# The second retention chunk ahead of the first attention chunk, low parts of weights in quarters, and a new order of passes, of gains and of the final norm, in an eight-core encoder layer

### What does this kernel compute?

```python
h  = rms_norm(x, norm1)
z  = h @ w_in            # columns for 4 retention heads, 8 attention heads and an indexer
# retention: scores with decay inside blocks, carried state, group norm, silu gate
# attention: indexer scores I[t,s] = sum_h w[t,h] * relu(q_idx[t,h] . k_idx[s]);
#            each query keeps its top 256 of 1024 keys (sample: 136 of 544) and attends over them
x += concat(retention, attention) @ w_out
x += square(relu(rms_norm(x, norm2) @ w_up)) @ w_down
y  = rms_norm(x, norm_final)
# prompt: 1024 frames of width 1024; sample: 32 frames with a cache of 512; d_ff 4096; all float32
```

### Which lines change?

Chunk R1 changes places with A0 in the order of chunks, so that R1's low part is shared by VectorE and GpSimd and A0's is GpSimd's alone. For A0 and Q4, GpSimd's low part is handed out as four items of two blocks each, placed between tiles. Three other changes are joined. The gain of norm1 for other tiles 2 to 6, GpSimd's before, goes to VectorE as an item of its own, and the rows of the sample follow the preparation of the tiles. The high part of a chunk is signalled in two halves, and the first full tile product of a chunk runs the 16 passes that need only the high part ahead of the 8 that need the low one. In the final norm, the first six of eight blocks are turned and squared between D13 and D14, D15's result is added in two halves, and the 4 sample rows are gained before they are turned and then scaled and stored by ScalarE.

```diff
-WEIGHTS = [("Q", 0), ("Q", 1), ("R", 0), ("tail", 0), ("Q", 2), ("Q", 3), ("A", 0), ("R", 1), ("Q", 4), ("R", 2), ("Q", 5), ("A", 1),
+WEIGHTS = [("Q", 0), ("Q", 1), ("R", 0), ("tail", 0), ("Q", 2), ("Q", 3), ("R", 1), ("A", 0), ("Q", 4), ("R", 2), ("Q", 5), ("A", 1),
            ("Q", 6), ("Q", 7), ("A", 2), ("R", 3), ("A", 3)]
 WEIGHTS += [("O", j) for j in range(4)] + [("U", j) for j in range(16)] + [("D", j) for j in range(16)]
...
-def hi_count(c):
-    return sum(b not in WHOLE for b in range(c + 1))
+def hi_count(c, half=1):
+    return 2 * sum(b not in WHOLE for b in range(c)) + half + 1
 
 
 def low_blocks(c, engine):
 
     if c in WHOLE:
         return None
-    if c > CHUNK_NO[("R", 2)] or c == CHUNK_NO[("A", 0)]:
+    if c > CHUNK_NO[("R", 2)] or c == CHUNK_NO[("R", 1)]:
         return (slice(0, KT // 2), slice(KT // 2, KT))[engine]
     return slice(0, KT) if (c <= CHUNK_NO[("tail", 0)] or c == CHUNK_NO[("R", 2)]) == (engine == 0) else None
...
 KT_LAG, ST_LAG = 3, 3
-Y_COLS = (slice(0, D - CW), slice(D - CW, D))
+Y_PARTS = (slice(0, KT - 2), slice(KT - 2, KT))
...
-GAIN_BY = {t: 0 if t == "q" else 1 for t in COLS}
+GAIN_BY = {t: 1 if t in (T_SMP, 0, 1) else 0 for t in COLS}
 RSTD = (2, 3, 10)
...
-    tl += [("prep", "q"), ("prep", T_SMP), ("rows", T_OWN), ("rows", T_MINE), ("rstd", 0)]
+    tl += [("gain", "q"), ("prep", "q"), ("prep", T_SMP), ("rows", T_OWN), ("rows", T_MINE), ("rstd", 0)]
     product(("Q", 0, T_OWN))
     product(("sm", "Q", 0))
     tl += [("prep", 0)]
     product(("Q", 1, T_OWN))
-    tl += [("prep", 1)]
+    tl += [("prep", 1), ("gain", 2)]
     split_now(CHUNK_NO[("R", 0)])
     product(("sm", "Q", 1))
-    tl += [("prep", 2)]
+    tl += [("gain", 3), ("prep", 2)]
     product(("Q", 0, T_MINE))
-    tl += [("prep", 3), ("rows", T_SMP), ("rstd", 1)]
-    tl += [("prep", 4), ("prep", 5), ("prep", 6), ("rw",)]
+    tl += [("gain", 4), ("prep", 3), ("gain", 5), ("prep", 4), ("gain", 6), ("prep", 5), ("prep", 6)]
+    tl += [("rows", T_SMP), ("rstd", 1), ("rw",)]
     split_now(CHUNK_NO[("tail", 0)])
     tile("R", 0, T_OWN)
...
-    tl.append(("split", CHUNK_NO[("A", 0)]))
+    tl.append(("split", CHUNK_NO[("R", 1)]))
     tile("R", 0, 4)
-    tl += [("qh", 2), ("low", CHUNK_NO[("A", 0)]), ("search", 1)]
+    tl += [("qh", 2), ("low", CHUNK_NO[("R", 1)]), ("search", 1)]
     tile("R", 0, 5)
     tl += [("pt", 2, 0), ("pt", 2, 1)]
     product(("Q", 3, T_MINE))
     tl.append(("qr", 3))
     later(2, ("qh", 3))
     for k in range(2):
-        later(3 + k, ("pt", 3, k))
+        later(7 + k, ("pt", 3, k))
     tile("R", 0, 6)
-    split_later(("R", 1))
+    later(1, ("split", CHUNK_NO[("A", 0)]))
+    for q in range(4):
+        later(3 + 2 * q, ("low", CHUNK_NO[("A", 0)], q))
+    chunk("R", 1)
+    later(1, ("split", CHUNK_NO[("Q", 4)]))
+    for q in range(4):
+        later(2 + 2 * q, ("low", CHUNK_NO[("Q", 4)], q))
     chunk("A", 0)
-    split_later(("Q", 4))
-    chunk("R", 1)
     split_now(CHUNK_NO[("R", 2)])
     tl.append(("select", 0))
...
-    tl += [("D", j) for j in range(16)]
-
-    tl += [("y", 0, 0), ("y", 0, 1), ("y", 1, 0), ("y", 1, 1)]
+    tl += [("D", j) for j in range(14)] + [("y", 0), ("D", 14), ("D", 15), ("y", 1)]
     return tl
...
+
+
+CHUNK_FIRST = {i[0:2]: i for i in reversed(TL) if i[0] in ("R", "A") and i[2] != T_SMP}
 
 
...
                     sp.dma_start(gfin[:, :], io["norm_final"].partition_broadcast(P)).then_inc(late_in, 16)
-                if item[0] == "y" and item[2]:
-                    kind = item[1]
-                    sp.wait_ge(y_done, kind + 1)
-                    sp.dma_start(io["y_prompt"] if kind == 0 else io["y_sample"], yo[0:M[kind], kind, :]).then_inc(y_out, 16)
+                    sp.wait_ge(y_att, len(STEP))
+                    sp.dma_start(gfc[:, :], io["norm_final_cols"]).then_inc(late_in, 16)
+                if item == ("y", 1):
+                    sp.wait_ge(y_done, 1)
+                    sp.dma_start(io["y_prompt"], yo[:, 0, :]).then_inc(y_out, 16)
             sp.wait_ge(ki_out, 32)
             for t in (T_OWN, T_SMP):
...
                         act.wait_ge(product, split_use(prev))
-                    copy(split(c)[:, 0, :, 0:w], raw(c)[:, :, 0:w]).then_inc(w_hi, 1)
+                    for half in range(2):
+                        k = slice(half * KT // 2, (half + 1) * KT // 2)
+                        copy(split(c)[:, 0, k, 0:w], raw(c)[:, k, 0:w]).then_inc(w_hi, 1)
                 elif kind == "Q":
                     _, j, t = item
...
                 elif kind == "y":
-                    _, k, late = item
-                    n, cols = 2 * k + late, Y_COLS[late]
-                    act.wait_ge(y_turned, n + 1)
-                    if n:
-                        act.wait_ge(y_ssq, n)
-                    act.activation(ysq[0:M[k], cols], y_psum(k)[:, cols], ACT.Square,
-                                   accum_out=sty[0:M[k], 4 if late else 0, k:k + 1]).then_inc(y_ssq, 1)
+                    late = item[1]
+                    cols = slice(Y_PARTS[late].start * P, Y_PARTS[late].stop * P)
+                    for k in range(2):
+                        act.wait_ge(y_turned, 3 * late + k + 1)
+                        act.activation(ysq[k][0:M[k], cols], y_psum(k)[0:M[k], cols], ACT.Square,
+                                       accum_out=sty[0:M[k], 2 * late, k:k + 1]).then_inc(y_ssq, 1)
                     if not late:
                         continue
-                    act.wait_ge(y_rec, k + 1)
-                    act.activation(sty[0:M[k], 3, k:k + 1], sty[0:M[k], 2, k:k + 1], ACT.Sqrt).then_inc(y_rstd, 1)
+                    for k in range(2):
+                        act.wait_ge(y_rec, k + 1)
+                        act.activation(sty[0:M[k], 4, k:k + 1], sty[0:M[k], 3, k:k + 1], ACT.Sqrt).then_inc(y_rstd, 1)
+                    act.wait_ge(y_rstd, 2)
+                    act.wait_ge(y_turned, 6)
+                    copy(yo[0:OWN_S, 1, :], y_psum(2)[0:OWN_S, :], sty[0:OWN_S, 4, 1:2]).then_inc(y_sample, 1)
+                    act.wait_ge(y_sample, 1)
+                    act.dma_start(io["y_sample"], yo[0:OWN_S, 1, :]).then_inc(y_out, 16)
...
-                    for i in range(k.start, k.stop):
+                    part = range(k.start, k.stop) if len(item) == 2 else range(2 * item[2], 2 * item[2] + 2)
+                    for i in part:
                         hi, lo = (split(c)[:, a, i, 0:w] for a in range(2))
                         ins = pool.tensor_tensor(lo, raw(c)[:, i, 0:w], hi.bitcast(F32), ALU.subtract)
-                    ins.then_inc(w_lo_pool, 1)
+                    if part.stop == k.stop:
+                        ins.then_inc(w_lo_pool, 1)
...
+                        if halfway is not None and (b, k) == (0, KT - 1):
+                            ins.then_inc(halfway, 1)
                 return ins
...
-            def tile_product(c, t, bank, w, paused=()):
+            def tile_product(c, t, bank, w, paused=(), first=False):
                 halves = split(c)
                 r = rows(t)
                 passes = [(a, b, k) for k in range(KT) for a, b in ((0, 0), (0, 1), (1, 0))]
+                if first:
+                    passes = [(a, 0, k) for k in range(KT) for a in range(2)] + [(0, 1, k) for k in range(KT)]
                 for q, (a, b, k) in enumerate(passes):
+                    if first and q in (0, KT):
+                        pe.wait_ge(w_hi, hi_count(c, q // KT))
+                    if q == 2 * KT or not first and q == 0:
+                        split_ready(c)
                     ins = pe.matmul(ps[0:r, bank, 0:w], tile_split(t, a, k), halves[:, b, k, 0:w],
                                     start=q == 0, stop=q == len(passes) - 1)
                     if q in paused:
...
                     x_ready(t)
-                    split_ready(c)
-                    tile_product(c, t, n % 3, CW).then_inc(product, 1)
+                    tile_product(c, t, n % 3, CW, first=True).then_inc(product, 1)
...
-                    split_ready(c)
-                    tile_product(c, t, n % 3, CW, paused=pauses(item)).then_inc(product, 1)
+                    tile_product(c, t, n % 3, CW, paused=pauses(item), first=item == CHUNK_FIRST[item[0:2]]).then_inc(product, 1)
...
                 elif kind == "y":
-                    _, k, late = item
-                    cols = Y_COLS[late]
-                    pe.wait_ge(x1_out, 3 + late)
+                    late = item[1]
+                    blocks = range(Y_PARTS[late].start, Y_PARTS[late].stop)
                     if late:
-                        pe.wait_ge(y_ssq, 2 * k + 1)
-                    for f in range(cols.start // P, cols.stop // P):
-                        ins = turn(y_psum(k)[:, f * P:(f + 1) * P], x1[:, f, QC[k]], P)
+                        pe.wait_ge(y_ssq, 2)
+                    else:
+                        pe.wait_ge(x1_out, 3)
+                    for f in blocks:
```

(97 more changed lines are left out.)

### What does the profiler show before the change?

How to read it: one execution, slowest core, us unless ns; L and a number is a source line. 1 busy time by engine, 2 the same in 40 slices (tenths; PEclk the granted TensorE clock), 3 DMA queues, 4 the chain that set the end, 5 groups by cost and what they waited for, 6 DMA issues and landing times.

```text
span 549.4 us, 10212 instructions; the slowest of 8 cores (546.2 to 549.4 us)
## 1 busy us (share of the span) xinstructions
PE 489.0 (89%) x3914; PEld 445.3 (81%) x3914; DVE 255.4 (46%) x596; ACT 216.4 (39%) x498; POOL 210.4 (38%) x350
## 2 busy tenths in 40 slices
PE   2648989979999699899889999999987999999994
PEld 1445967969899598699669879989877999999993
DVE  2385476999999936335444442125443210100002
ACT  2657566554434235544673663335432110100002
POOL 0392162999785075658527453233200000000000
PEclk9977989998999799999999999999997999999997
DMA  8985202220020400221330220161399999884001
GB/s 237 333 297 176 105 1 79 78 79 1 10 81 8 166 20 2 81 97 29 103 143 1 54 89 2 62 189 48 98 309 340 305 348 366 317 298 160 1 1 41
DMA packets 17391, 70.87 MB, mean 129 GB/s; under 512 B 3856, under 2 KB 6808, under 8 KB 10688
## 3 DMA queue, kind: packets, MB, share of 16 engines
q1 hardware_dynamic: 17344, 70.22, 38.8%
HBM read 68.44 MB, written 1.76 MB: 128 GB/s over the span
## 4 chain that ended last, share of the span: by engine, by line
PE 63%; DVE 19%; issue 5%; ACT 5%; DMA 4%; POOL 3%; SPq 1%; ACTq 0%; DVEq 0%
PE psum L1325 23%; PE psum L1314 21%; DVE mask_bias L1676 8%; DMA x_in_more<-in_xT_other 3%; PE psum L1352 3%; DVE select_state L1716 3%; PE psum L1405 3%; PE psum L1543 2%; PE psum L1510 2%; PE psum L1610 1%; PE psum L1380 1%; POOL x_in_more L1257 1%; DVE w_split L1794 1%; DMA x<-in_xT_own 1%; DVE att_pT L1905 1%
## 5 line engine op out<-in xcount | busy, mean ns | idle before, releaser
L1325 PE MATMUL psum<-w_split,x_split 128*128 128x256 f32 x1344 | 175.5, 288 | 1.0 <-ACT att_qT L1006 1.0
L1325 PEld LDWEIGHTS psum<-w_split,x_split 128*128 128x128 f32 x1344 | 166.9, 193 | 2.7 <-ACT att_qT L1006 1.5
L1006 ACT ACTIVATE z_tiles<-psum,rms 128x256 f32<-128x256 f32 (+1 forms) x64 | 30.2, 472 | 99.5 <-PE psum L1325 91.8
L831 POOL TENSOR_TENSOR rope_tmp<-z_tiles,sin 128x128 f32<-128x128 f32 (+1 forms) x64 | 30.4, 475 | 90.5 <-ACT z_tiles L1006 89.4
L1267 POOL TENSOR_TENSOR w_split<-w_raw,w_split 128x256 fp32r<-128x256 f32 x64 | 51.0, 828 | 25.4 <-ACT w_split L1006 25.0
L1314 PE MATMUL psum<-h,w_late 128*128 128x132 f32 x512 | 59.7, 279 | 0.0
L1314 PEld LDWEIGHTS psum<-h,w_late 128*128 128x128 f32 x512 | 59.1, 190 | 0.0
L1314 PE MATMUL psum<-u,w_late 128*128 128x132 f32 x512 | 57.8, 276 | 0.0
L1314 PEld LDWEIGHTS psum<-u,w_late 128*128 128x128 f32 x512 | 57.7, 190 | 0.0
L1325 PE MATMUL psum<-w_split,own_split 128*128 128x256 f32 x336 | 47.5, 302 | 11.1 <-DVE w_split L1794 11.1
L1325 PEld LDWEIGHTS psum<-w_split,own_split 128*128 128x128 f32 x336 | 45.0, 208 | 12.4 <-ACT own_z L1006 7.2
(11 more groups left out here) (239 smaller groups left out, 749.0 us busy)
## 6 DMA issues: line engine op xcount, KB each, us to landing
w_late<-in_w_chunks SPq DMA_DIRECT2D x36, 1024.0 KB, 11.0
w_raw<-in_w_chunks SPq DMA_DIRECT2D x15, 1024.0 KB, 5.6
heads_out<-in_x_other SPq DMA_DIRECT2D x4, 512.0 KB, 8.7
x_in_more<-in_xT_other SPq DMA_DIRECT2D x3, 512.0 KB, 17.6
x_rows<-in_x_other SPq DMA_DIRECT2D x3, 512.0 KB, 8.9
w_raw_more<-in_w_chunks SPq DMA_DIRECT2D x1, 1024.0 KB, 17.2
z_tiles<-in_cache_kT SPq DMA_DIRECT2D x4, 256.0 KB, 2.9
z_tiles<-in_cache_v SPq DMA_DIRECT2D x4, 256.0 KB, 2.7
```

Source lines behind the costliest of these rows:

```text
L831: chain(eng.tensor_tensor(b, exchanged(v), s, ALU.mult))
L1006: return act.activation(out, in_, ACT.Copy, scale=scale)
L1325: ins = pe.matmul(ps[0:r, bank, 0:w], tile_split(t, a, k), halves[:, b, k, 0:w], start=q == 0, stop=q == len(passes) - 1)
```

### How long did it take before?

| what | us |
|---|---|
| median of 3 runs | 553.57 (553.0 to 554.17) |
| the profiled execution | 551.5, span of its slowest core 549.4 |
| TensorE matmul busy | 489.0 (89%) |
| VectorE, ScalarE, GpSimd busy | 255.4, 216.4, 210.4 |

### What happened to the run time?

Change in run time: -1.5%.

The changed kernel takes 544.12 us (542.92 to 545.45); the kernel before, run beside it, 553.29 us. The ratio is 0.9854, with a 95% interval of 0.9823 to 0.9885: 9.2 us less by the medians, at least 6.4 us by the interval.

The account below looks back on a forecast made before the run. TensorE was taken to bound most of the kernel, except at the start, the search's end and the kernel's end. The terms 1.6 + 3.6 + 0.5 + 0.8 = 6.5 us gave 547.0 us, range 542.5 to 551.0.

Parts of the forecast that it names:

- The main cause: In the search: retention ahead of attention and GpSimd's low parts in quarters mostly move TensorE's slack; counted as nothing.
- which nothing shortens: Strongest way to slower: tail starts 3 us later, the search passes this on, giving 555.5 us; slower by over 0.2%: 0.09.
- The order of the chunks: Within the search: running retention ahead of attention mostly moves TensorE's slack, because the search sets this end; counted as nothing.
- The start: Tail products: five gains given to VectorE let them start near 41.8, 1.6 us earlier, and the search should shift as well.
- The order of passes: End of the search, R2: 16 of 24 passes need only the high part and fit into the wait; 3.6 us.
- The 0.5 us: At the other chunks: the same order of passes, put at 0.5 us.
- The final norm: The end: three quarters of the chain moves ahead of D14, costing TensorE nearly 2 us there; counted as 0.8 us.

### Why was the prediction right on the whole, and what it missed?

The forecast was 547.0 us, 6.5 us less; measured were 544.1 us, 9.2 us less. The direction was right, and the time lies inside the range of 542.5 to 551.0. Its largest single cause was put at nothing, and of the terms that it did count one was too large and one too small; that their sum came so near is in part luck.

**The main cause, which the forecast counted as zero.** It said that the order of the chunks and the quarters of GpSimd's low parts only move TensorE's slack inside the search, "because the search sets this end". That the search sets it was right; that the change leaves its length alone was wrong. VectorE's search had one small instruction standing for 6.6 us on every core while GpSimd ran the eight operations of a weight chunk's low part back to back. Cut into pieces of two (0.65 us for that instruction with the cut alone), they let it through, and the search takes 75.6 us in place of 80.0. With the eight operations put back in a row and everything else as changed, the kernel took 551.97 us, a ratio of 0.9989 to the kernel before where the change has 0.9854: 7.5 us lost, with the stall on all eight cores and a search of 80.4 us. With only the cut made in the kernel before, the search fell to 75.0 us as well. The row of 6.59 us was in the chain of waits of the kernel before; it was read as a part of a search "which nothing shortens".

**The order of the chunks.** Also counted as nothing. It doesn't shorten the search (75.0 us with the attention chunk first again), but it gives the quarters room: an attention tile costs GpSimd five operations, a retention tile three. The cut alone brought 3.0 us (ratio 0.9945): TensorE waited for GpSimd's low parts of the attention chunk, 2.4 us at the longest, ran at a lower clock behind it, and was late at the search's end. With the attention chunk first and all else as changed it was 546.1 us (ratio 0.9892), about 2 us of the gain. The cut, the order, the passes and the norm, each undone alone, lose 7.5, 2.1, 1.5 and about 2 us, together more than the 9.2 us gained: what one brings depends on the others.

**The start.** Five gains move from GpSimd to VectorE, said to bring the tail products 1.6 us forward, to 41.8 us. Measured: 1.7 us, to 41.78 (medians of the cores). The gains went as said: 1.22 us each on VectorE, with GpSimd idle beside them. But the path's last step was another. VectorE was free at 39.8 us, ahead of the 40.6 counted, and then stood idle for 1.21 us on every core until ScalarE had the high part of the tail's weights; the two differences cancel, and that the start came out to the tenth is luck. The start of the search moved by 2.0 us. No run undid this part alone. Over all the traces, the three kernels with the old gains start the tail products at 43.1 to 43.6 us (medians of the cores) and the five with the new ones at 41.7 to 42.3 us; the start of the search scatters more, 102.6 to 103.9 us against 101.9 to 102.6 us.

**The order of passes.** Said to hide 3.6 us of the wait at the end of the search, and 0.5 us elsewhere. The mechanism was right and the size too large: with the old order of passes the kernel took 546.2 us (ratio 0.9881, 1.5 us of the gain), and the stretch from the search's end to the end of that product was 2.3 us longer, not 3.6. The 0.5 us was not measured apart. The sum took two thirds of a product of 5.42 us, a product that ran at the lower clock after 4.35 us of idling; with the shorter search the wait is shorter by itself (2.8 to 2.9 us on five cores with the old passes, 1.4 us on three) and with it the product (4.4 and 3.08 us).

**The final norm.** Said to bring 0.8 us, with nearly 2 us of turns moved ahead of D14. The turns there take 1.97 us. The part behind the last product shrank by 2.9 us, from 9.7 to 6.8 us, and the net gain was near 2 us. The sample's chain was no longer behind the prompt's, and both stores went out 3.2 to 3.3 us after the last product, where the large one had gone out after 4.8 us (539.59 to 544.41) and the small one after 7.6 us.

**What was given back.** Of the 10.3 us that R2's first tile had gained, 8.6 us were left at the output projection. TensorE's work behind that tile is the same (1507 instructions up to the output projection on core 0, before and after), but it now waits 1.2 us for a weighting that stands behind four low-part operations of GpSimd; these took 4.7 to 5.0 us together while VectorE was at its own two-input work, against 1.4 us for two elsewhere. Both engines still get in each other's way, at another place. What the remaining half microsecond went into is not shown.

### What carries over to other kernels?

In a serial chain of small instructions, look for one that is many times as long as its sisters (here forty times), and at what another engine runs back to back beside it; a run of operations handed out in pieces can be worth more than any operation saved. Before cutting it, ask whether the engine that gets the pieces has room between them: where it is nearly full, the backlog comes out as a wait on the engine that was idle before. And a term read off a product that ran at the low clock must not be counted at that length once the wait in front of it is gone.

### What did the runs show of the hardware?

- VectorE's instruction with two inputs in SBUF stood for 6.6 us while GpSimd ran about ten operations in a row (1.40 us for two, 5.55 us for eight, and one of 0.46 us); with pieces of two it stood 0.65 us at the same place. Instructions with one input (0.15 us, and the 1.28 us counts) kept their length. The Trainium skill, "SBUF — State Buffer", section "SBUF: two separate sides", says that the port pair which VectorE and GpSimd share is an exclusive lock: of a VectorE instruction with two SBUF inputs and a GpSimd operation that reads SBUF, the one that starts first holds it for its whole length, and the other is blocked. The trace agrees in what waits and goes further in how long: across eight GpSimd instructions of 0.7 us, not one.
- Not every run of eight does it. The next one of the kernel before, at 153.93 us for 5.61 us, let the same kind of instruction through in 0.33 and 0.66 us:

```profile
155.03 0.33 DVE L1716 SCALAR_TENSOR_TENSOR select_state<-select_state 128x1 uint32<-128x1 uint32 x1
...
157.49 0.66 DVE L1716 SCALAR_TENSOR_TENSOR select_state<-select_state 128x1 uint32<-128x1 uint32 x1
```

  What tells the two apart stays open; no run tried it.
- Both engines lose by the conflict: beside GpSimd's gains VectorE's low part of R0's weights took 3.82 us, and 2.28 us in the changed kernel, where those gains are gone. A gain on GpSimd took 1.9 us with no such work of VectorE beside it, and 2.9 us with it.
